# Two-layer hybrid decoder trunk: half of the pre-MLP norm moved into the MLP, and a wait split by chunks

### What is the reference?

```python
mix = jnp.concatenate([o_gla, o_dil], axis=-1) @ w_out[i]
h = h + rmsnorm(mix, post_mix_g[i])
xn = rmsnorm(h, pre_mlp_g[i])
f = jnp.square(jax.nn.relu(xn @ w_mlp_in[i])) @ w_mlp_out[i]
h = h + rmsnorm(f, post_mlp_g[i])
```

### What does the change do?

The output projection's tiles 0 and 1 wait for the first chunk of the last head pair, and tile 2 waits for all chunks. In `out_proj`, ACT takes the second norm (square of `h`, root, `xsM`) of the first eight tiles alone. The norms of tiles 8 to 15 move to `up(0)` of the MLP, one in each of its eight blocks, behind the block's fourth square. The third product of `up(0)` waits for one scaled tile fewer, so that it need not wait for the last but one. The count of roots per layer goes from 18 to 24, since the roots of tiles 8 to 15 are formed singly.

```diff
         def out_proj(l):                                   # PE
-            nc.tensor.wait_ge(v_amix, (l * 4 + 4) * 8)
             nc.tensor.wait_ge(v_gmix, (l + 1) * 16)
             for t in range(16):
+                if t == 2:
+                    nc.tensor.wait_ge(v_amix, (l * 4 + 4) * 8)
+                elif t % 4 == 0:
+                    nc.tensor.wait_ge(v_amix, (l * 4 + 3) * 8 + t // 2 + 2)
...
                             elif q == 2:                   # PE, up
-                                nc.tensor.wait_ge(v_est, l * 32 + 15)
+                                nc.tensor.wait_ge(v_est, l * 32 + 14)
...
         def out_proj(l):                                   # ACT
-            for t in range(18):
+            for t in range(16):
                 u = t - 2
+                both = 0 <= u < 8
...
                 act_(out=junk[:, :], in_=PP[t % 3][:, :], func=AF.Square, accum_out=ss2[:, t, 0:1]).then_inc(a_pss, 1)
+                if both:
                     nc.scalar.wait_ge(v_h, l * 32 + u + 1)
+                    nc.scalar.wait_ge(a_pss, l * 16 + t + 1)
                     act_(out=junk[:, :], in_=h[:, u, :], func=AF.Square, accum_out=ss2[:, t, 1:2]).then_inc(a_nss, 1)
                     nc.scalar.wait_ge(a_nss, l * 32 + 16 + u + 1)
+                nc.scalar.wait_ge(a_pss, l * 16 + t + 1)
+                root(l, l * 24 + t, ss2[:, t, 0:2 if both else 1])
+                if both:
+                    scaled_mlp(l, u, l * 24 + t)
+
+        def root(l, k, tile):
+            act_(out=tile, in_=tile, func=AF.Ln, scale=1.0 / D, bias=epsc[:, 0:1]).then_inc(a_pln, 1)
+            nc.scalar.wait_ge(a_pln, k + 1)
+            act_(out=tile, in_=tile, func=AF.Exp, scale=-0.5).then_inc(a_prs, 1)
+
+        def scaled_mlp(l, u, k):
+            nc.scalar.wait_ge(a_prs, k + 1)
+            nc.scalar.mul(out=xsM[u][:, :], in_=h[:, u, :], mul=ss2[:, u + 2, 1:2]).then_inc(a_xs, 1)
+
+        def norm_mlp(l, u):
+            nc.scalar.wait_ge(v_h, l * 32 + u + 1)
+            if u > 8:
+                nc.scalar.wait_ge(a_nss, l * 32 + 16 + u)
+            else:
+                nc.scalar.wait_ge(a_pss, l * 16 + 16)
+            act_(out=junk[:, :], in_=h[:, u, :], func=AF.Square, accum_out=ss2[:, u + 2, 1:2]).then_inc(a_nss, 1)
+            nc.scalar.wait_ge(a_nss, l * 32 + 16 + u + 1)
+            k = l * 24 + 16 + u - 8
+            root(l, k, ss2[:, u + 2, 1:2])
+            scaled_mlp(l, u, k)
...
                         act_(out=sqr[:, q % 2, :], in_=bank(HB[q % 4]), func=AF.Square).then_inc(a_hsq, 1)   # ACT, up
+                        if hf == 0 and q == 3:
+                            norm_mlp(l, 8 + fb)
...
-                nc.vector.wait_ge(a_prs, l * 18 + t + 1)   # DVE, out_proj
+                nc.vector.wait_ge(a_prs, l * 24 + t + 1)
```

More of the change, by code:

```diff
@@ L1009, in out_proj @@
         def out_proj(l):
-            for t in range(18):
+            for t in range(16):
                 u = t - 2
[L1013 to L1025, removed]
+                both = 0 <= u < 8
+                nc.scalar.wait_ge(p_out, l * 16 + t + 1)
+                if t == 0:
+                    nc.scalar.wait_ge(a_nss, l * 32 + 16)
+                    nc.scalar.wait_ge(a_ess, l * 16)
+                    nc.scalar.wait_ge(v_est, l * 32)
+                elif 3 <= t < 11:
+                    nc.scalar.wait_ge(a_nss, l * 32 + 16 + u)
+                else:
+                    nc.scalar.wait_ge(a_pss, l * 16 + t)
+                act_(out=junk[:, :], in_=PP[t % 3][:, :], func=AF.Square, accum_out=ss2[:, t, 0:1]).then_inc(a_pss, 1)
+                if both:
@@ L1026, in out_proj @@
                     nc.scalar.wait_ge(v_h, l * 32 + u + 1)
-                    nc.scalar.wait_ge(a_pss, l * 16 + min(t + 1, 16))
-                    if t >= 16:
-                        nc.scalar.wait_ge(a_nss, l * 32 + 16 + u)
+                    nc.scalar.wait_ge(a_pss, l * 16 + t + 1)
                     act_(out=junk[:, :], in_=h[:, u, :], func=AF.Square, accum_out=ss2[:, t, 1:2]).then_inc(a_nss, 1)
-                csl = slice(0 if t < 16 else 1, 2 if u >= 0 else 1)
-                nc.scalar.wait_ge(a_pss, l * 16 + min(t + 1, 16))
@@ L1033, in out_proj @@
-                if u >= 0:
                     nc.scalar.wait_ge(a_nss, l * 32 + 16 + u + 1)
[L1035 to L1040, removed]
+                nc.scalar.wait_ge(a_pss, l * 16 + t + 1)
```

### What does the profiler show before the change?

The page is one execution under the profiler, slowest core; times in us unless marked ns, Lnnn a source line. Parts: engine busy times, 40 slices in busy tenths (PEclk is TensorE's granted clock), DMA queues, the critical chain, the costliest instruction groups (busy, mean ns, idle before and its releaser), DMA issues.

```text
span 1985.7 us, 32056 instructions; the slowest of 8 cores (1976.6 to 1985.7 us)
## 1 busy us (share of the span) xinstructions
PE 1845.0 (93%) x11728; PEld 894.7 (45%) x11728; DVE 841.6 (42%) x1102; ACT 952.5 (48%) x1538; POOL 99.0 (5%) x109
## 2 busy tenths in 40 slices
PE   4999998798999999999989988888989999999998
PEld 2444454443444444444544444444434444444443
DVE  4557534265340045205574683432743300550074
ACT  7357666676320044116854585665953101440174
POOL 2000000000000000010020000000000000000000
PEclk9999999898999999999999999998999999999999
DMA  9603422651454555664353123255235445547523
GB/s 236 112 1 44 96 49 66 89 161 31 67 84 64 85 70 79 88 104 73 140 123 65 13 50 78 52 103 128 82 53 73 77 69 80 78 72 107 89 70 128
DMA packets 155927, 165.32 MB, mean 83 GB/s; under 512 B 55008, under 2 KB 141184, under 8 KB 155520
## 3 DMA queue, kind: packets, MB, share of 16 engines
q0 software_dynamic: 89584, 93.97, 33.1%
q1 hardware_dynamic: 66192, 69.30, 11.4%
HBM read 234.15 MB, written 23.07 MB: 130 GB/s over the span
## 4 chain that ended last, share of the span: by engine, by line
PE 77%; issue 8%; ACT 8%; DVE 4%; DMA 1%; ACTq 0%; DVEq 0%; POOL 0%; POOLq 0%
PE pp L336 39%; PE pp L746 22%; PE pp L573 3%; PE pp L639 2%; PE pp L598 2%; PE pp L611 2%; ACT junk L1024 1%; ACT rs L994 1%; DMA wbV<-w_in 1%; PE pp L689 1%; ACT rs L996 1%; PE pp L535 1%; DVE mixT L1345 1%; PE pp L366 1%; PE pp L518 1%
## 5 line engine op out<-in xcount | busy, mean ns | idle before, releaser
L1403 DVE SCALAR_TENSOR_TENSOR hidT<-pp,sqr 128x512 bf16<-128x512 f32 x256 | 175.2, 690 | 423.8 <-ACT sqr L1060 423.8
L1060 ACT ACTIVATE sqr<-pp 128x512 f32<-128x512 f32 x256 | 152.6, 597 | 261.4 <-PE pp L336 233.0
L336 PE MATMUL pp<-x2T,wbA 128*128 128x512 bf16 x1024 | 228.3, 384 | 16.3 <-DVE hidT L1403 15.2
L746 PE MATMUL pp<-wbA,hidT 128*128 128x512 bf16 x1024 | 224.9, 379 | 0.0
L746 PE MATMUL pp<-wbB,hidT 128*128 128x512 bf16 x1024 | 224.3, 379 | 0.0
L336 PE MATMUL pp<-x2T,wbB 128*128 128x512 bf16 x1024 | 223.6, 379 | 0.0
L1077 ACT COPY fbuf<-pp 128x512 f32<-128x512 f32 x64 | 37.3, 582 | 388.2 <-PE pp L746 388.2
L984 ACT ACTIVATE ebf<-pp 128x1024 bf16<-128x1024 f32 (+1 forms) x120 | 121.1, 1009 | 102.9 <-PE pp L611 98.7
L336 PEld LDWEIGHTS pp<-x2T,wbA 128*128 128x128 bf16 x1024 | 100.8, 99 | 141.2 <-issue 23.6
L336 PEld LDWEIGHTS pp<-x2T,wbB 128*128 128x128 bf16 x1024 | 100.2, 98 | 120.8
L746 PEld LDWEIGHTS pp<-wbB,hidT 128*128 128x128 bf16 x1024 | 100.0, 98 | 119.9
(11 more groups left out here) (152 smaller groups left out, 2338.1 us busy)
## 6 DMA issues: line engine op xcount, KB each, us to landing
h<-x SPq DMA_DIRECT2D x32, 512.0 KB, 15.8
wbA<-w_mlp_in POOLq DMA_DIRECT2D x16, 1024.0 KB, 10.8
wbB<-w_mlp_in POOLq DMA_DIRECT2D x16, 1024.0 KB, 10.7
wbA<-w_mlp_out POOLq DMA_DIRECT2D x16, 1024.0 KB, 9.8
wbB<-w_mlp_out POOLq DMA_DIRECT2D x16, 1024.0 KB, 9.9
Vn<-v_natural SPq DMA_DIRECT2D x16, 768.0 KB, 6.8
h_between<-h SPq DMA_DIRECT2D x16, 512.0 KB, 2.6
h<-h_between SPq DMA_DIRECT2D x16, 512.0 KB, 13.8
```

Source lines behind the costliest of these rows:

```text
L336: ins = nc.tensor.matmul(ps, lhsT=lhs_list[i], rhs=rhs_list[i], start=(i == 0), stop=(i == n - 1))
L746: ins = nc.tensor.matmul(bank(OB[tt]), lhsT=hidT[:, blk * 8 + fc, tt * 128:(tt + 1) * 128], rhs=wb[:, fc, :], start=(blk == 0 and fc == 0) ...
L1060: act_(out=sqr[:, q % 2, :], in_=bank(HB[q % 4]), func=AF.Square).then_inc(a_hsq, 1)
L1403: v.scalar_tensor_tensor(out=hidT[:, fb * 4 + q // 2, (q % 2) * 512:(q % 2 + 1) * 512], in0=bank(HB[q % 4]), scalar=0.0, in1=sqr[:, q % 2, ...
```

### What were the times without the change?

| What | Value |
|---|---|
| Time, median of 2 runs | 1983.52 us (1982.9 to 1984.14) |
| The profiled execution's own time | 1986.7 us |
| Its span on the slowest core | 1985.7 us |
| Spans of the eight cores | 1976.6 to 1985.7 us |
| PE busy | 1845.0 us (93%) |
| ACT busy | 952.5 us (48%) |
| DVE busy | 841.6 us (42%) |
| Chain of waits, by engine | PE 77%, issue 8%, ACT 8%, DVE 4%, DMA 1% |
| Granted TensorE clock, mean of each core | 0.978 to 0.986 |

### Faster or slower?

The kernel now needs 1.4% less time.

| What | Before | After |
|---|---|---|
| Time, median of the same measurement | 1986.42 us | 1957.76 us |
| Ratio, with 95% interval | | 0.9861 (0.9847 to 0.9875) |
| Time of the profiled execution | 1986.7 us | 1957.67 us |
| Its span on the slowest core | 1985.7 us | 1956.6 us |
| Chain of waits, by engine | PE 77%, issue 8%, ACT 8%, DVE 4% | PE 82%, ACT 6%, issue 6%, DVE 4% |

The change is worth about 28 us, 1.4%, and the forecast was 1956 us with a range of 1947 to 1967. Some executions ran slow, with the cores of one half of the chip at a lower clock; the medians of the kernel before and of the experiments take them in, the ratios leave them out and are the numbers to go by.

A forecast was written before the change was run, and what follows sets the result against it. PE was taken to set the time. Savings of 6.9 us (attention gaps), 16 us (up(0) waits) and 4.2 us (slow matmuls) sum to 27 us, with no PE cost for moved norms, giving 1956 us, range 1947 to 1967.

The forecast's parts named there:

- The projection starts earlier by both attention gaps, 6.9 us: Before the output projection PE waits for the last attention units; the early start uses both gaps, worth about 6.9 us.
- The fifth MLP product starts near 7 us behind the first: In up(0), PE runs through from 461.69; fifth product near 468.9 instead of 476.91, 8.0 us per layer, 16 in all.
- matmuls behind the gap regain 2.5 and 1.7 us: In up(0), matmuls ran slowly after the idle stretch; keeping PE busy should save 2.5 and 1.7 us more.
- ACT takes its first `sqr` about 11 us sooner: At the start of up(0), ACT without the eight second norms catches up with PE's last tiles, about 11 us sooner.
- The moved norms cost PE nothing: In up(0), a 2.96 us norm delays the next sqr about 2.4 us; ACT catches up within the block.
- the ring of four banks: In up(0), PE's four banks let it go on for three more products, 5.2 us, while a norm delays ACT.
- The strongest way to the other side: Ring doesn't absorb the norms; sixteen each stop PE 2.96 us, 47 us against 27 gained, 2004 us; slower by over 2%: 0.02.
- The sum: Total predicted gain over both layers: 6.9 us attention gaps, 16 us up(0) waits, 4.2 us slow matmuls, 27 us.

### Why was the prediction right?

The main cause of the gain is that PE no longer waits for ACT at the start of the MLP: the first of its blocks took 24.55 and 24.06 us in the two layers and takes 13.81 us in each now. Before, PE had finished the projection's last product, made the four MLP products that fit into its ring of banks, and stood still for 7.6 us in each layer while ACT worked off norms that nobody needed yet. With the norms moved into `up(0)`, the first half of the MLP, and the wait for the attention as before, the kernel took 1967.47 us and had a ratio of 0.9903 to before, about 19 us. The earlier start of the projection is the smaller cause: alone it took 1977.28 us, ratio 0.9948, about 10 us. Both together gave 0.9861.

Point by point:

- *The projection starts earlier by both attention gaps, 6.9 us.* Right. PE's waits of 6.9 us there are gone, and with the split wait alone the later wait for the first `hidT` stayed at 7.6 us, so the gain was not given back to ACT.
- *The fifth MLP product starts near 7 us behind the first, 8.0 us sooner per layer, and matmuls behind the gap regain 2.5 and 1.7 us.* Right, and slightly low. That is 20.2 us in all; the first blocks lost 21.0 us. Of these, 16.3 us were waits (8.0 us in layer 0 and 8.3 us in layer 1: 7.6 us ahead of the fifth product, the rest ahead of the third), and 4.7 us slow matmuls.
- *ACT takes its first `sqr` about 11 us sooner.* Right: it was 13.6 us behind PE's first MLP product and is 2.0 us behind it now. The sum needed all of the eight norms: with only the last two moved, 3.64 us of the wait stayed in a layer and the kernel took 1966.16 us, ratio 0.9896.
- *The moved norms cost PE nothing: each makes the next `sqr` 2.4 us late, and the ring of four banks lets PE go on for 5.2 us.* Right in its outcome, but the margin was put too wide, at 2.8 us. The `sqr` is late by 1.7 us (DVE waits 2.75 us for it, where it waits 1.03 us in the steady blocks), and the prediction's own rows give 1.8, 2.96 less ACT's idle 1.13. The 5.2 us must also pay for squaring the late product and writing its `hidT`, 1.4 us (466.23 to 467.6). The bank was free at 467.6 and needed at 469.36, a margin of about 1.8 us by the trace and 1.6 us by a run with longer insertions. When the moved work was stretched from 2.97 to 6.51 us, PE stopped in 14 places for 25.5 us in all and the kernel took 1986.54 us, as much as before the change. The strongest way to the other side, that each norm stops PE for its full length, named a real limit, but one that begins only behind that margin.
- *Left out of the sum:* the projection's first products had run at a granted clock of 0.56 (layer 0, six microseconds) behind the gap. Without the gap the first 80 matmuls took 17.43 us, where they had taken 20.28 and 19.03 us; the projection as a whole fell by 2.4 us and by 1.2 us. Against that the last gated embedding, which the change does not touch, took 2.3 us more in the profile, at a lower clock (0.79 from 1874 to 1884). There the 16 matmuls behind a wait of 2.53 us ran slowly on all eight cores of the kernel after, 5.3 to 6.2 us, and on none of the kernel before, 3.62 us; why stays open.

The sum was 27 us. The two traces show 29.0 us, and the ratio gives 0.0139 times 1986.42, 27.6 us. The two omissions, 3.6 us in the projections and 2.3 us in the embedding, are of opposite sign and in part cancel. That the time was met within 2 us, more closely than the single terms were, is luck; the two waits and their cause are not.

The Trainium skill, "Perfetto Trace Analysis", section "Optimization Strategy", says that where the busiest engine changes over the kernel, interleaving the two regimes may help. The trace agrees in part: PE was the busiest engine in both stages (56.48 of 58 us in the projection, all of the 97.6 us of the blocks behind it), but ACT's load changed, from 49.87 of 58 us to 33.99 of 97.6 us, and moving 17 us of its work from the one to the other left the second stretch at 97.6 us. The Trainium skill, "TensorE: Matmul & The Clock Gate", section "HAM oscillation — how this bites in real kernels", says that idle gaps of TensorE bring its clock down to the half level, so that the matmuls behind a gap pay a second time. The trace agrees for this gap: behind 7.61 us of idle time 22 matmuls took 7.33 us, at a granted clock of 0.74 (477.0 to 486.2), and 64 matmuls without a gap take 13.98 us. For shorter gaps it depends on the core, as the last section shows.

### What carries over to other kernels?

Look at what a helper engine still has to do at the moment when the main engine finishes a stage: work that only a later stage needs belongs behind the next stage's first outputs. Price the new place by latency and not by load: the inserted piece must be shorter than what the buffers hold, counted from the last output ahead of it, or the main engine stops once for each insertion (here 2.97 us passed and 6.51 us did not). Add to each gap that is taken away the slow matmuls behind it, which were worth about a fifth of the larger gain here (21.0 us less two gaps of 8.0 and 8.3 us).

### What did the runs show of the hardware?

- The same gap doesn't always bring the clock down. In the last gated embedding PE waits 2.53 us for a cast in both traces. In the kernel before, on core 0, the 16 matmuls behind it took 3.62 us at a granted clock of 1.00; in the kernel after, on core 6, they took 6.04 us, at 0.87 and then 0.79 in two stretches of 10 us. All eight cores of each kernel agree in this: 3.62 us before, 5.3 to 6.2 us after. But with only two norms moved, the same wait was followed by 4.6 us on four cores (granted clock 0.83 in the 10 us around it on core 6) and by 3.62 us on the other four (1.00 on core 7), so that neither the gap nor the kernel decides it. In the same run, the wait of 3.6 us in layer 0 left the granted clock at 1.00 on core 2 (first block 17.6 us), and on core 6 it was 0.72 in the 10 us behind the wait (first block 20.4 us). Over the eight cores that stage took 89.6 to 90.4 us before and 90.0 to 92.4 us after, with no change in its code. The rows are from PE's timeline, of the kernel before and of the kernel after:

```profile
1903.51 0.61 PE L779 MATMUL pp<-ident_sb,xs 128*128 128x128 bf16 x8 [2.53 <-ACT xs L1111]
1903.95 3.62 PE L336 MATMUL pp<-wgt,hT 128*128 128x512 bf16 x16
```

```profile
1872.42 1.01 PE L783 MATMUL pp<-ident_sb,xs 128*128 128x128 bf16 x8 [2.53 <-ACT xs L1131]
1873.23 6.04 PE L336 MATMUL pp<-wgt,hT 128*128 128x512 bf16 x16
```

- Even short waits brought it down on some cores, and mostly did not. With the moved norms stretched from 2.97 to 6.51 us, PE waited 1.8 to 2.1 us ahead of every block. In layer 0 the granted clock was 1.00 from 471.9 to 566.0, and the 64 matmuls between two such waits took 13.97 us; all eight cores show the same. In layer 1 four of the eight cores fell to the half level (0.5, 1.2 GHz) once, each behind a wait of 2.06 us. On core 7 the 64 matmuls took 15.66 us there, and the granted clock from 1457 to 1475 was 0.91; core 0, with the same wait, stayed at 1.00:

```profile
1461.30 15.66 PE L337 MATMUL pp<-x2T,wbA 128*128 128x512 bf16 x64 [2.06 <-DVE hidT L1427]
```
